# Attention over 1152 keys: the order of turns, scores and the value product in rounds of a pair of units

**Profile.** How to read it: one execution, slowest core, us unless ns; L and a number is a source line. 1 busy time by engine, 2 the same in 40 slices (tenths; PEclk the granted TensorE clock), 3 DMA queues, 4 the chain that set the end, 5 groups by cost and what they waited for, 6 DMA issues and landing times. The chain is left out here.

```text
span 3455.6 us, 50657 instructions
## 1 busy us (share of the span) xinstructions
PE 3221.2 (93%) x19786; PEld 2869.0 (83%) x19786; DVE 1335.3 (39%) x2283; ACT 1526.0 (44%) x2904; POOL 1515.8 (44%) x880
## 2 busy tenths in 40 slices
PE   4999899897899999999979998998789999999998
PEld 2999787785789889989869996887677899999897
DVE  3154366675621141141123435666756113112112
ACT  4223355544554454454442234554356444444443
POOL 1352101136655565565544321011467556556554
PEclk6999899998999999999989998999899999999999
DMA  5222401674544444444431223036355445444443
GB/s 202 55 81 99 127 1 43 176 278 135 174 130 125 145 134 126 143 133 124 145 101 41 85 102 110 1 90 200 131 175 160 127 125 162 128 124 153 139 123 115
DMA packets 357948, 429.43 MB, mean 124 GB/s; under 512 B 35328, under 2 KB 290320, under 8 KB 357200
## 3 DMA queue, kind: packets, MB, share of 16 engines
q1 hardware_dynamic: 357568, 426.07, 39.8%
q10 hardware_dynamic: 144, 0.13, 0.0%
HBM read 375.56 MB, written 50.57 MB: 123 GB/s over the span
## 5 line engine op out<-in xcount | busy, mean ns | idle before, releaser
L2330 POOL TENSOR_TENSOR w_lo<-w_raw,w_hi 128x1024 fp32r<-128x1024 f32 x432 | 1053.3, 2439 | 730.6 <-ACT w_hi L2251 730.5
L2251 ACT CAST w_hi<-w_raw 128x1024 fp32r<-128x1024 f32 x432 | 453.2, 1049 | 921.7 <-PE ps L2201 548.8
L2360 DVE TENSOR_TENSOR u_lo<-mix,u_hi 128x384 fp32r<-128x384 f32 x192 | 265.2, 1381 | 1208.0 <-ACT u_hi L2262 1208.0
L2199 PE MATMUL ps<-h_hi,w_hi 128*128 128x384 f32 x1536 | 519.8, 338 | 2.5 <-ACT mix L2258 2.5
L2201 PE MATMUL ps<-h_hi,w_lo 128*128 128x384 f32 x1536 | 519.1, 338 | 0.0
L2200 PE MATMUL ps<-h_lo,w_hi 128*128 128x384 f32 x1536 | 518.3, 337 | 0.0
L2216 PE MATMUL ps<-w_hi,u_hi 128*128 128x512 f32 x1152 | 456.1, 396 | 0.0
L2218 PE MATMUL ps<-w_hi,u_lo 128*128 128x512 f32 x1152 | 455.5, 395 | 0.0
L2217 PE MATMUL ps<-w_lo,u_hi 128*128 128x512 f32 x1152 | 454.6, 395 | 0.0
L1185 PE MATMUL ps<-h_hi,p_w_hi 128*128 128x384 f32 x960 | 331.0, 345 | 21.7 <-POOL p_w_lo L1399 21.7
L1187 PE MATMUL ps<-h_hi,p_w_lo 128*128 128x384 f32 x960 | 324.3, 338 | 0.0
(11 more groups left out here) (267 smaller groups left out, 5294.8 us busy)
## 6 DMA issues: line engine op xcount, KB each, us to landing
w_raw<-in_w_ffn_up SPq DMA_DIRECT2D x192, 512.0 KB, 4.0
w_raw<-in_w_ffn_down SPq DMA_DIRECT2D x192, 512.0 KB, 3.3
ring<-in_w_ada SPq DMA_DIRECT2D x80, 512.0 KB, 5.9
w_raw<-in_w_in SPq DMA_DIRECT2D x34, 512.0 KB, 4.0
out_y_sample<-x SPq DMA_DIRECT2D x32, 512.0 KB, 3.0
w_raw<-in_w_out SPq DMA_DIRECT2D x30, 512.0 KB, 3.5
x<-out_y_sample SPq DMA_DIRECT2D x24, 512.0 KB, 4.9
w_raw<-in_w_out SPq DMA_DIRECT2D x36, 256.0 KB, 4.2
```

Source lines behind the costliest of these rows:

```text
L2199: pe.matmul(ps[:, 6, 0:CW], wh[:, k, :], hi[:, k, cc], start=(k == 0), stop=False)
L2251: act.copy(w_hi[:, i % 3, :], raw[:, i % 3, :]).then_inc(sem("piece_hi"), 1)
L2330: pool.tensor_tensor(w_lo[:, i % 3, :], raw[:, i % 3, :], w_hi[:, i % 3, :].bitcast(F32), ALU.subtract).then_inc(sem("piece_lo"), 1)
L2360: dve.tensor_tensor(u_lo[:, j % 2, m, :], square[:, i % 2, :], u_hi[:, j % 2, m, :].bitcast(F32), ALU.subtract).then_inc(sem("m_u_lo"), 1)
```

**Starting point.**

| | before |
|---|---|
| median of 3 runs | 3460.1 us (3456.45 to 3463.22) |
| the profiled execution's own time | 3457.57 us |
| its span | 3455.6 us |
| mean granted TensorE clock | 0.963 |
| PE, PEld busy | 3221.2 us (93%), 2869.0 us (83%) |
| ACT, DVE, POOL busy | 44%, 39%, 44% |
| 480 to 500 us (within mixer A, layer 0): PE, DVE, ACT busy of 20 us | 19.45, 12.01, 10.65; granted clock 1.00 |

**Computes.**

```python
def latent_mixer(h, ck_a, cv_a, ...):
    qa = axial_rope(rms_norm(split_heads(qa, H_ATTN), q_norm), row, col)
    ka = axial_rope(rms_norm(split_heads(ka, KV_ATTN), k_norm), row, col)
    out_a = gqa_attention(qa, jnp.concatenate([ka, ck_a.astype(ka.dtype)], axis=1),
                          jnp.concatenate([split_heads(va, KV_ATTN), cv_a.astype(va.dtype)], axis=1))
    ...
def context_mixer(h, ...):
    ...
    out_a = gqa_attention(qa, ka, va)
```

**Patch.** TensorE's order becomes one round for each pair p: both units' turns, the scores of the next two units, then the whole value product of pair p itself (before, the product of a pair came while the next pair was worked on). ScalarE and VectorE follow in the same rounds: ScalarE copies for both units, takes the turned denominators of the pair before, then makes two exponentials; VectorE copies for both units, spreads the denominators, takes two maxima, then writes the output of the pair before. The groups of a unit no longer alternate over all units: of an even unit VectorE copies the first two and ScalarE the last, of an odd unit ScalarE copies the first and last and VectorE the middle one.

```diff
--- before.py
+++ after.py
@@ -651,7 +651,7 @@
                 for i, u in enumerate(units):
                     g0 = []
                     for g in range((u["n"] // P + 2) // 3):
-                        e = len(groups) % 2
+                        e = ((1, 1, 0), (0, 1, 0))[i % 2][g]
                         count[e] += 1
                         g0.append((len(groups), e, count[e], 3 * g, min(3 * g + 3, u["n"] // P)))
                         groups.append(g0[-1])
@@ -695,37 +695,30 @@
                                 mm = pe.transpose(PTp(i, k, k + 1), P_sb[:, i % 2, k * P:(k + 1) * P], ident[:, :])
                             mm.then_inc(turned, 1)
 
-                    def apply(p, half_):
-
-
+                    def apply(p):
                         pair = (2 * p, 2 * p + 1)
                         nk = units[2 * p]["n"] // P
-                        middle = (nk + 1) // 2
-                        if half_ == 0:
-                            if p >= 2:
-                                pe.wait_ge(out_done, p - 1)
-                            for i in pair:
-                                for gi, e, n, a, b in units[i]["groups"]:
-                                    pe.wait_ge(copied[e], n)
-                        for k in range(0, middle) if half_ == 0 else range(middle, nk):
+                        if p >= 2:
+                            pe.wait_ge(out_done, p - 1)
+                        for i in pair:
+                            for gi, e, n, a, b in units[i]["groups"]:
+                                pe.wait_ge(copied[e], n)
+                        for k in range(nk):
                             for j, i in enumerate(pair):
                                 pe.matmul(out_p(p)[half(j), :], units[i]["v"][k], PT[:, i % 4, k * P:(k + 1) * P],
                                           start=(k == 0), stop=(k == nk - 1))
-                        if half_ == 1:
-                            pe.wait_ge(rden_spread, p + 1)
-                            pe.transpose(rden_p(p), spread[:, p % 2, :, :].rearrange("p j d -> p (j d)"), ident[:, :]).then_inc(rden_turned, 1)
-
+                        pe.wait_ge(rden_spread, p + 1)
+                        pe.transpose(rden_p(p), spread[:, p % 2, :, :].rearrange("p j d -> p (j d)"), ident[:, :]).then_inc(rden_turned, 1)
 
                     scores(0)
                     scores(1)
-                    for i in range(nu):
-                        turn(i)
-                        if i >= 2:
-                            apply(i // 2 - 1, i % 2)
-                        if i + 2 < nu:
-                            scores(i + 2)
-                    apply(nu // 2 - 1, 0)
-                    apply(nu // 2 - 1, 1)
+                    for p in range(nu // 2):
+                        turn(2 * p)
+                        turn(2 * p + 1)
+                        for i in (2 * p + 2, 2 * p + 3):
+                            if i < nu:
+                                scores(i)
+                        apply(p)
 
                 def copy_groups(eng, e, i):
                     for gi, ge, n, a, b in units[i]["groups"]:
@@ -744,7 +737,6 @@
 
                             act.wait_ge(turned, units[i - 2]["groups"][-1][0] + 1)
                         if i >= 4:
-
                             act.wait_ge(rden_spread, i // 2 - 1)
                         act.activation(P_sb[:, i % 2, 0:n], S(i, 0, n), ACT.Exp, bias=nmax[:, i % 4:i % 4 + 1],
                                        accum_out=den[:, i % 4:i % 4 + 1]).then_inc(exp_done, 1)
@@ -755,12 +747,15 @@
                             act.wait_ge(out_done, p - 1)
                         act.copy(rden_T[:, p % 2, :], rden_p(p)).then_inc(rden_copied, 1)
                     exp(0)
-                    for i in range(nu):
-                        copy_groups(act, 0, i)
-                        if i + 1 < nu:
-                            exp(i + 1)
-                        if i % 2 == 1 and i >= 3:
-                            take_rden(i // 2 - 1)
+                    exp(1)
+                    for p in range(nu // 2):
+                        copy_groups(act, 0, 2 * p)
+                        copy_groups(act, 0, 2 * p + 1)
+                        if p >= 1:
+                            take_rden(p - 1)
+                        for i in (2 * p + 2, 2 * p + 3):
+                            if i < nu:
+                                exp(i)
                     take_rden(nu // 2 - 1)
 
                 def vector(dve):
@@ -782,15 +777,15 @@
                         dve.tensor_tensor(units[2 * p]["out"], out_p(p), rden_T[:, p % 2, :], ALU.mult).then_inc(out_done, 1)
                     maximum(0)
                     maximum(1)
-                    for i in range(nu):
-                        copy_groups(dve, 1, i)
-                        if i % 2 == 1:
-                            spread_rden(i // 2)
-                        elif i >= 4:
-                            output(i // 2 - 2)
-                        if i + 2 < nu:
-                            maximum(i + 2)
-                    output(nu // 2 - 2)
+                    for p in range(nu // 2):
+                        copy_groups(dve, 1, 2 * p)
+                        copy_groups(dve, 1, 2 * p + 1)
+                        spread_rden(p)
+                        for i in (2 * p + 2, 2 * p + 3):
+                            if i < nu:
+                                maximum(i)
+                        if p >= 1:
+                            output(p - 1)
                     output(nu // 2 - 1)
 
                 return tensor, scalar, vector
```

**Forecast.** TensorE was taken to bound the kernel where the change acts: 7.36 - 0.34 - 0.34 = 6.68 us a round, 48 x 0.68 = 33 us less about 3 us, giving 3430 us, with a range of 3421 to 3446 us.

**Outcome.** Faster: a run takes 1.2% less time than it did.

| | before | after |
|---|---|---|
| median | 3459.84 us (3456.45 to 3463.22, 4 runs) | 3418.94 us (3410.9 to 3422.12, 4 runs) |
| ratio | | 0.9878, 95% interval 0.9866 to 0.989 |
| span of the profiled execution | 3455.6 us | 3417.9 us |
| mean granted TensorE clock | 0.963 | 0.965 |
| 440 to 540 us: PE, PEld, DVE, ACT busy of 100 us | 97.61, 81.57, 61.92, 55.87 | 100.00, 91.28, 71.53, 62.53 |

The work is the same (50657 instructions in both), and the busy time of VectorE and ScalarE over the whole kernel is too (1335.3 and 1334.4 us, 1526.0 and 1524.2 us).

The account below looks back on a forecast made before the run.

Parts of the forecast that it names:

- TensorE sets the pace: Where the change acts, TensorE limits: a round of two latent units takes 7.36 us, its weight loads following closely.
- two of four switches go: Merging the half-width value products leaves two of four switches between full-width and half-width work, removing 0.34 us a round.
- the 0.34 us wait goes: Scores' wait for VectorE's copy of turned probabilities, expected to go because the second turn (0.97 us) comes ahead.
- the loop through maxima and exponentials: Across engines, scores to maximum, maximum, exponentials, second turn and hand-over: near 6.5 us, just under TensorE's round.
- TensorE's 6.68: Forecast TensorE round in us: 7.36 less 0.34 for switches and 0.34 for the wait.
- strongest way to the other side: Costlier hand-overs, both maxima and exponentials in series before the second turn: round 7.5 us, kernel 3467 us; slower, chance 0.06.
- 48 rounds of 0.68 us: 24 latent pairs in each of two layers, each round saving 0.68 us: 33 us in all.
- the ends of the stages: About 3 us taken off the gain for the prompt's short units and the ends of each stage.
- The size of the wait: The scores' wait for VectorE's copy was counted as 0.34 us a round.
- Which unit waited: The even unit's scores were said to wait 0.34 us for VectorE's copy of the turned probabilities.

**Why the time ended at 3419 us, and where the prediction missed.**

**The main cause.** In mixer A's attention TensorE sets the pace (97.6 us busy of 100 before), so every gap between its weight loads is kernel time. The old order lost 0.78 us of each 7.36 us round of two units, and the new one does not: 22 steady rounds took 161.71 us before and 144.62 after in layer 0, 161.68 and 144.91 in layer 1. The two layers' rounds are 33.9 us of the 41.5 that the two attention stages lost; the rest is in their first rounds (below). The parts of a round are these.

*The wait for the copies, 0.42 us a round.* The scores of a unit overwrite the banks from which the probabilities of the unit two before are copied. VectorE had two such copies behind its own maximum of 1.36 us, and TensorE waited 0.34 us for them, once in a round; in the kernel before:

```profile
488.65 1.36 DVE L770 TENSOR_REDUCE small<-ps 128x1 f32<-128x1152 f32 x1 [1.53 <-PE ps L688]
...
489.92 1.01 DVE L736 COPY hT<-ps 128x384 f32<-128x384 f32 x2
...
490.57 0.14 PEld L716 LDWEIGHTS ps<-ident_sb,attn_a_rden_spread 128*128 128x128 f32 x1 [0.17 <-issue]
```

The two copies end at 490.93, and the scores that wait for them start at 491.05. Giving VectorE one copy of three, with all else in the old order, took this wait away: a round of 6.94 us and 3438.6 us (ratio to the kernel before 0.9933, 0.9916 to 0.995). The new order takes it away by another way: both turns and the other unit's scores stand in between, and with the old split of the copies put back into it the kernel took 3417.9 us, the same as the changed kernel's 3418.9. So the new split of the copies, which the change has too, is not what made it faster.

*The gaps around the value product, 0.36 us a round.* The product loads 64 columns of weights, all else 128, and at each change the next load starts 0.17 us late with no wait behind it (after the scores in the new order it shows no idle row, and starts about 0.12 us late); four changes became two. With the product loading 128 columns the gaps vanished from the timeline, in the old order and with the same waits; with one half-width matmul put between two turns of the changed kernel, two more of them appeared in each round, and the kernel took 3446.6 us, 27.6 more than the changed one. The Trainium skill's page "TensorEngine Tiling (Array Packing)", section "Key Properties", says that a change of the tiling mode, other than a change of tile within a mode, drains TensorE; by that rule the two half products in one piece must save two drains, and the trace agrees in this, that merging them took 0.36 us off a round; that the gaps are drains, it does not show.

*The order is what lets both be had.* The two half products put together in the old order made the kernel slower, 3480.4 us: the two gaps went, but the even unit's scores, now straight behind its turn, waited 1.16 us for the copies.

**Point by point.** The prediction said that TensorE sets the pace, that two of four switches go (0.34 us; 0.36 measured), that the 0.34 us wait goes, and that the loop through maxima and exponentials, which it put near 6.5 us, stays just under TensorE's 6.68. These steps held: the second exponential ended about 0.2 us before the second turn needed it. Its strongest way to the other side, both maxima and both exponentials in series ahead of the second turn, a round of 7.5 us, did not come: the first exponential ran beside the second maximum. The prediction's own terms, added up that way, would have given 7.7 us (1.41 + 2 x 1.36 + 2 x 1.3 + 0.97).

It forecast 30 us, 48 rounds of 0.68 us less 3 us for the ends of the stages, and 41 came, more than its range allowed. Two terms of that sum were mis-sized, and one reading was wrong:

- *The size of the wait.* The idle row of 0.34 us was taken as all that the wait costs. Where nothing waits, the next load also starts beside the small load in front of it: from the denominators' turn to what follows it was 0.48 us before and 0.06 after, 0.42 less. A round fell to 6.57 us, not 6.68, and 44 steady rounds gave 33.9 us where 29.9 would have come by the forecast: 4 us of the miss.
- *The ends of the stages.* A loss of 3 us was put down for the prompt's short units and the ends. They gained. The head of the stage, from its first scores to those of unit 9, the fourth latent unit, went from 19.4 to 16.7 us in layer 0 and from 20.8 to 16.2 in layer 1, and the tails gave 0.2 us each: 7.6 us in both layers. The forecast's 48 rounds less 3 us left 0.3 us of loss for what lies outside the 44 steady rounds: 8 us of the miss. The two terms bring the forecast's 29.6 us to the 41.5 of the two stages in the profiled executions; the medians of the whole kernel differ by 40.9. In layer 0 of the kernel before, the scores of the first latent units waited 1.60, 1.07 and 1.56 us for copies; the new order has no such wait. With the old order for the prompt's six units alone, the rest new, the heads took 18.2 and 19.2 us, so 4.5 us of the heads' 7.2 were lost again. Part of the heads' gain is the clock's: the granted clock stood at 0.50 for 10.4 and 16.6 us of the heads before, 10.9 and 9.7 after, and 14.7 and 13.1 in the run with the prompt's old order.
- *Which unit waited.* The prediction named the even unit's scores. It was the odd unit's: the wait of 0.34 us comes right behind the denominators' turn, which stands only in the odd unit's turn of the loop. The conclusion did not suffer: in the new order the even unit's scores (1.15 us) stand between the second turn and the odd unit's scores, more cover than the even unit has in the second turn (0.97 us).

**Left open.** How far the time of the prompt's order alone differs from the changed kernel's can't be told by the runs (ratios 0.9905, 0.9888 to 0.9921, and 0.9878, 0.9866 to 0.989). How much of the heads' gain is the order's and how much comes from where the granted clock rose is not shown; the heads rest on one trace each. And no run has the new order with the product in two pieces: that the two gaps are 0.36 us of the round there is what is left of 0.78 after the wait's 0.42.

**What to carry to other kernels.**

When one engine is busy throughout, list the starts of its loads and look for the fixed small gaps as well as the waits: here 0.17 us at each change of the load's width, and 0.42 us at one wait. Group work of the same width, but put other work between a result that must be copied out and the work that takes its place; grouping without that cover made the kernel 0.5% slower here, and with it the whole change made it 1.2% faster. And read the filling of a pipeline as well as its steady round: the first rounds held longer waits (up to 1.60 us) than the steady ones (0.34 us). When two orders are compared there, cut both at a place with the same work behind it, and look at the granted clock up to it.

**What the hardware showed that was not expected.**

Two half-width matmuls on the two halves of the output partitions cost as much as one at full width. The value product's 36 weight loads of 64 columns took 1.92 us in their two parts; with 128 columns, the same moving columns and the same count, they took 4.02 us (from the first start of each part to the start of what follows), and the kernel went from 3438.6 to 3507.9 us. The Trainium skill's page "TensorEngine Tiling (Array Packing)", section "Theoretical Speedup", gives up to twofold where a dimension of the matmul is at most 64, and the trace comes out a little above that, with a factor of 2.1 for the loads. The gaps of 0.17 us, four in a round, are the price of that: 0.68 us against 2.1 us, and with them the factor is 1.5. A lone half-width matmul, with no partner for the other half, cost 0.18 us beside its two gaps, where one in the row of pairs costs 0.11.
